# Loading attention's values of steps 5 to 54 through ScalarE's DMA queue in a decoder layer

### Which function is being tuned?

```python
o, lse = dilated_gather_attention(aq, kcat, vcat, dil, window // dil)   # mixer A, three (window, dilation) pairs
...
past_k = pool_k[page_table].reshape(b, PAST_LEN, B_HEADS, 2, HEAD_DIM)  # mixer B
past_v = pool_v[page_table].reshape(b, PAST_LEN, B_HEADS, B_VDIM)
b_out = diff_head_norm(diff_attention_rows(bq, pos, k_all, v_all, lam), subln_g, lam_init)
```

### What was edited?

ScalarE's program calls its own copy of the value loader. After the copy of key part 0 in step n it issues the values (5 to 54) whose ring tiles the values of step n - 10 have freed. Paged values load their four page numbers into registers of the issuing engine (before, the key load's numbers were used again). The sync queue keeps the keys and values 0 to 4 and 55 to 63.

```diff
+            def page_numbers(queue, seq, c):
+                numbers[seq, c] = nc.values_load_multi_w_load_instructions(
+                    pages[0:1, seq * NPAGE + 4 * c:seq * NPAGE + 4 * c + 4], engines=[queue], min_val=0,
+                    max_val=diff_k.shape[1] - 1)[1]
+
             def load_keys(n):
...
                 if m == 1:
-                    numbers[seq, c] = nc.values_load_multi_w_load_instructions(
...
+                    page_numbers(mybir.EngineType.SP, seq, c)
...
-            def load_values(v):
+            def load_values(v, eng=eng):
                 u, m, s, c = value_step(v)
                 seq = sequence(u, s)
+                if m == 1:
+                    page_numbers(mybir.EngineType.SP if eng is nc.sync else mybir.EngineType.Activation, seq, c)
...
             for n in range(AHEAD, STEPS):
                 load_keys(n)
-                if n - LAG >= AHEAD:
-                    load_values(n - LAG)
...
-        def attend_scalar():
+        def attend_scalar(load_values):
...
                 evacuate(n, 0)
+                for k in range(AHEAD, STEPS - LAG):
+                    if freed_steps(value_step, k) == v:
+                        load_values(k, eng)
                 if v >= 0 and v % UNIT < 4:
                     copy_weights(v)
...
-            attend_scalar()
+            _, load_values = attend_loads()
+            attend_scalar(load_values)
```

More of the change, by code:

```diff
@@ L2172, in load_keys @@
                 if m == 1:
-                    numbers[seq, c] = nc.values_load_multi_w_load_instructions(
-                        pages[0:1, seq * NPAGE + 4 * c:seq * NPAGE + 4 * c + 4], engines=[mybir.EngineType.SP], min_val=0,
-                        max_val=diff_k.shape[1] - 1)[1]
+                    page_numbers(mybir.EngineType.SP, seq, c)
                 free = freed_steps(key_step, n)
```

### What did one profiled run look like?

One profiled execution on the slowest core, in us unless ns is written; L12 is line 12 of the kernel. 1 busy time (PEld: TensorE's weight loads), 2 busy tenths in 40 slices (PEclk: granted clock), 3 DMA queues, 4 the chain that ended last, 5 costly groups with the idle time before them and its releaser, 6 DMA issues.

```text
span 1446.1 us, 27725 instructions
## 1 busy us (share of the span) xinstructions
PE 1377.4 (95%) x10683; PEld 1157.2 (80%) x10683; DVE 938.2 (65%) x1685; ACT 556.9 (39%) x1103; POOL 244.1 (17%) x269
## 2 busy tenths in 40 slices
PE   3999989999999999998999999999999999999997
PEld 3788988899998878884666666667889988899986
DVE  1322483599965656545656656658899975799848
ACT  3421343044542422124455444444554431345520
POOL 1000220155500000001110111000054400455200
PEclk9999999999999999999999999999999999999999
DMA  9998254143333133356799999994123324333431
GB/s 283 371 378 319 74 161 146 30 117 89 94 119 109 34 128 106 119 194 226 255 356 376 338 371 334 370 382 128 52 73 89 106 84 131 95 88 91 130 117 66
DMA packets 183021, 257.75 MB, mean 178 GB/s; under 512 B 11419, under 2 KB 103329, under 8 KB 182890
## 3 DMA queue, kind: packets, MB, share of 16 engines
q1 hardware_dynamic: 182890, 255.97, 52.8%
HBM read 248.05 MB, written 7.88 MB: 177 GB/s over the span
## 4 chain that ended last, share of the span: by engine, by line
PE 62%; issue 21%; DVE 7%; DMA 4%; SPq 2%; ACT 2%; POOL 1%; DVEq 0%; ACTq 0%; POOLq 0%
PE ps L1242 18%; PE ps L596 15%; PE ps L2281 6%; PE ps L340 6%; PE ps L2293 3%; PE ps L2347 3%; DVE ring_lo L1234 3%; PE ps L600 2%; DMA ring_raw<-in_ffn_w_in_dram 2%; PE ps L1630 2%; DMA wada<-in_w_ada_dram 2%; PE ps L2374 1%; SPq L2212 1%; PE ps L324 1%; PE ps L2391 1%
## 5 line engine op out<-in xcount | busy, mean ns | idle before, releaser
L1234 DVE TENSOR_TENSOR ring_lo<-ring_raw,ring_hi 128x512 fp32r<-128x512 f32 x293 | 267.4, 946 | 66.8 <-ACT ring_hi L1222 63.3
L1222 ACT ACTIVATE ring_hi<-ring_raw 128x512 fp32r<-128x512 f32 x326 | 187.6, 620 | 163.2 <-DMA ring_raw<-in_ffn_w_out_dram 94.2
L596 PE MATMUL ps<-ring_hi,f 128*128 128x512 f32 x704 | 217.1, 390 | 0.0
L1242 PE MATMUL ps<-hhi,ring_hi 128*128 128x288 f32 x588 | 174.8, 297 | 6.4 <-DVE last_lo L1234 2.4
L1242 PE MATMUL ps<-hlo,ring_hi 128*128 128x288 f32 x588 | 173.2, 295 | 0.0
L596 PEld LDWEIGHTS ps<-ring_hi,f 128*128 128x128 f32 x704 | 131.8, 188 | 27.0
L2281 PEld LDWEIGHTS ps<-ident,k_ring 128*128 128x128 f32 x832 | 89.7, 141 | 59.9 <-issue 37.1
L596 PE MATMUL ps<-ring_lo,f 128*128 128x512 f32 x352 | 137.0, 389 | 0.0
L1242 PE MATMUL ps<-hhi,ring_lo 128*128 128x288 f32 x456 | 134.3, 294 | 0.0
L2281 PE MATMUL ps<-ident,k_ring 128*128 128x128 f32 x832 | 121.7, 283 | 5.3 <-ACT KC L2494 2.5
L1242 PE MATMUL ps<-sumhi,ring_hi 128*128 128x288 f32 x396 | 118.6, 299 | 7.2 <-DVE tmp L1449 4.7
(11 more groups left out here) (295 smaller groups left out, 2814.0 us busy)
## 6 DMA issues: line engine op xcount, KB each, us to landing
wada<-in_w_ada_dram SPq DMA_DIRECT2D x18, 2048.0 KB, 14.2
ring_raw<-in_ffn_w_in_dram SPq DMA_DIRECT2D x140, 256.0 KB, 3.0
k_ring<-in_cache_diff_k_dram SPq DMA_DIRECT2D x128, 256.0 KB, 4.3
ring_raw<-in_ffn_w_out_dram SPq DMA_DIRECT2D x88, 256.0 KB, 3.3
v_rest<-in_cache_diff_v_dram SPq DMA_DIRECT2D x72, 256.0 KB, 4.9
k_ring<-in_cache_win_k_dram SPq DMA_DIRECT2D x16, 768.0 KB, 6.6
w<-in_w_qkv_dram SPq DMA_DIRECT2D x21, 512.0 KB, 3.7
w<-in_ffn_w_in_dram SPq DMA_DIRECT2D x18, 512.0 KB, 8.0
```

The source lines that it names most:

```text
L596: m = nc.tensor.matmul(ps[:, bank, :], x, w, start=(first and n == 0), stop=(last and n == 2), skip_group_check=True)
L1222: eng.activation(hi_of(g, i)[:], raw_of(g, i)[:], ACT.Copy).then_inc(sem("g_hi"), 1)
L1234: eng.tensor_tensor(lo_of(g, i)[:], raw_of(g, i)[:], hi_of(g, i)[:].bitcast(F32), ALU.subtract).then_inc(sem("g_lo"), 1)
L1242: m = nc.tensor.matmul(ps[:, bank, 0:TH], w, x, start=(first and n == 0), stop=(last and n == 2), skip_group_check=True)
```

### How fast was the old version?

| | before |
|---|---|
| median of 3 runs (lowest to highest) | 1445.9 us (1445.44 to 1446.72) |
| profiled execution: its time, its span | 1447.9 us, 1446.1 us |
| TensorE busy | 1377.4 us, 95% |
| VectorE busy | 938.2 us, 65% |
| ScalarE busy | 556.9 us, 39% |
| one DMA queue of the kernel | 255.97 MB, 52.8% of 16 engines' span |
| 800 to 840 us (attention): TensorE, VectorE, ScalarE busy | 38.28, 24.58, 19.84 us |
| the same 40 us: DMA share, GB/s, granted clock | 0.98, 359, 1.00 |

### What happened to the run time?

New time over old: 1.0402, so slower.

The kernel became slower: 1503.95 us (median of 8 runs, 1500.35 to 1507.7) against 1446.18 us, a ratio of 1.0402 with a 95% interval of 1.0384 to 1.042, or 57.8 us more. The profiled execution took 1503.76 us, its span is 1502.0 us.

What follows compares the result with a forecast made beforehand. The prediction took TensorE as attention's limit, soon waiting on ScalarE's copies. It added 31 us for paged-value steps and 4 us for end reloads, +35 us, giving 1481 us, range 1457 to 1506.

Steps and rivals of the forecast that it cites:

- The limit: Attention: TensorE busy 38.28 of 40 us (800 to 840 us), no DMA wait there, so a second queue shortens nothing.
- absorbed in the idle half: Attention: ScalarE busy only half the stage, so issue delays are absorbed, 1445 us; within 0.2% was given 0.04.
- The length on ScalarE: Each of 24 paged-value steps: number load 0.98 us with asserts plus four issues 1.88 us, about 2.9 us.
- The slack: Weight-copying paged steps: of 2.9 us, 0.77 and 0.31 us are free, so TensorE waits 1.8 us in each.
- the prediction's sum: The 24 paged-value steps in attention: 12 x 1.8 + 12 x 0.8 = 31 us.
- the prediction's 0.8 us each: Twelve paged steps without weight copies: second key copy late, 2.9 - 1.35 - 0.78 = 0.8 us each.
- Window values: 26 attention steps: one transfer issue of about 0.43 us each fits into the 0.77 us, so no cost.
- The end: Eight late steps: sync queue reloads numbers, 8 x 0.98 us ahead of output projection's weights; 4 us counted.
- the sum of 35 us: Whole kernel: 31 us from paged-value steps plus 4 us from number reloads at the end, +35 us.
- the loop's term: Attention loop: delays behind ScalarE's paged-value issues in 24 steps, 31 us; window values add nothing.

### Why was the prediction right, and what it undersized?

The main cause: with paged values issued through ScalarE, ScalarE's sequencer is occupied for 3.3 us between its first key copy of a step and the copies that TensorE waits for next, in the 24 steps that issue paged values (the paged steps). This is shown, not argued: with all transfers left on the sync queue, and ScalarE only loading unused page numbers for 3.5 us in the same places, the kernel took 1493.93 us, 48.6 us more than the kernel before, where the change took 57.8 us more. With 1.3 us there it took 1449.86 us, 4.5 us more.

**The limit.** The prediction held that TensorE's step and its hand-overs with ScalarE bound attention, and that no value load was late, so the second queue had nothing to win. That was right: in the changed kernel no wait of TensorE inside the loop is for a transfer, and the loop only lost. The Trainium skill, in "DMA: Bandwidth & Descriptors", section "Issuing engines are not separate DMA queues", states that transfers of all issuing engines run on the same 16 DMA engines, and that starting them from several engines saves only the sequencer time of starting them. The traces agree: the two queues together move the 255.97 MB that one moved before, nothing became faster by it, and the sequencer time was taken from an engine that had it to spare and given to one that did not.

**Busy share is not room.** ScalarE was busy 20 of 40 us in attention, and still had no place for 3.3 us at once. The prediction named "absorbed in the idle half" as its strongest rival; it fell, because the idle time lies in pieces: in the 24 paged steps of the kernel before, the copy that TensorE needs next began 0.65 to 2.08 us after the first key copy.

**The length on ScalarE: 2.9 us estimated, 3.33 us measured.** The durations carried over from the sync engine were right (0.15 us for a register operation, 1.83 instead of 1.88 us for the four issues with what lies between them). Left out were the gaps of about 0.03 us around the register operations and their asserts, the register instructions ahead of the first issue, and 0.10 us ahead of the weight copy.

**The slack: read from the wrong steps.** The prediction took it from a step without a paged value load, where the weight copy came 0.77 us after the key copy and 0.31 us before TensorE needed it, and got 1.8 us for a weight-copying step. In six of the twelve weight-copying steps that the change hits, TensorE was already waiting for the weight copy, by 0.2 to 0.34 us, and none of the twelve had slack: in the kernel with unused numbers, the four in steps 17 to 20, at a granted clock of 1.00, grew by 2.65, 2.07, 2.86 and 2.04 us, and their weight copies began later after the key copy by 2.65, 2.07, 2.87 and 2.04. Steps 14 to 22 there, eight of them paged, lost 14.2 us in all; the prediction's sum gives 31 / 3 = 10.4 us. For the paged steps that copy no weights the prediction's 0.8 us each was nearer: 12.5 us in all instead of 9.6.

**The clock: not in the sum.** In the three stretches of the loop that hold the paged steps (14 to 22, 30 to 38 and 46 to 54), 50.3 us longer in all, TensorE was busy 15.2 us more for the same work, at a granted clock of 0.91 instead of 1.00. What of it reaches the end is less, since slow work also fills waits. In the changed kernel the delays of the 12 weight copies (against the first key copy, and compared with the kernel before) add up to 26.56 us, and their steps grew by 36.94. The 10.4 us beyond lie in seven steps, all with a granted clock of 0.70 to 0.90; the other five, three of them at 0.85 to 0.87, grew by just their delay. In the kernel with unused numbers the delays add up to 28.3 us and the growth to 31.3; the 3.0 us beyond lie in the two steps below full clock (0.80 and 0.78). So, read from the traces, the clock took about 10 of the 57.8 us. With the 12.5 us of the paged steps that copy no weights, this makes up the 49.4 us of the 24 steps, and nothing is left over for a competition of the two queues; the prediction said 31 us for them.

**Window values.** The prediction said that 26 steps issue one window transfer each, which fits into the gap and costs nothing. There are 20 such steps, six of which issue two; in the changed kernel they hold 1.1 us more in all, so the cost was right. With the window values alone moved, without the slowed steps, the kernel took 1456.52 us, 11.2 us more, and TensorE waited 9.3 us for later key pages, which the prediction had not seen.

**The end.** The prediction counted 4 of the 8 us of number reloads on the sync queue. Most were paid: behind the loop the trace shows 7.9 us more than before (5.3 us more than the longest end of a kernel without reloads), and with the reloads left out the kernel took 1496.63 us, 7.3 us less. The reloads delay the last values, for which TensorE waits 4.6 us in all, and then the output projection's weights: VectorE waits for them in program order, and its next result, the scaled attention output On, is what TensorE waits 6.0 us for (1.5 without the reloads, 1.7 before).

So the direction, both places and the mechanism held; the sum of 35 us was too small because the loop's term measured 50 us instead of 31 and the end's 5 to 8 instead of 4. The measured time lay 2 us inside the upper end of the range, so the range held only narrowly.

### What carries over to other kernels?

Before an issue is moved to a compute engine, count its whole sequencer length (number loads, register operations, each issue and the gaps between) and set it against the shortest gap between two hand-overs in the very steps where it will stand, not against the engine's busy share. An engine that waits for a semaphore half of the time is not free if what it does next is waited for. When a load leaves a queue, look at what its numbers were shared with: the copy that stayed behind began to reload them, ahead of the transfers that end the stage.

### What did the runs show of the hardware?

In step 18 after the change, a load of four page numbers and four issues took 3.33 us on ScalarE, from the start of the copy ahead of them to the start of the next copy; only the first instruction, of 0.31 us, ran beside that copy.

The granted clock fell within single steps, behind waits of TensorE for a weight copy. These are windows of steps 17, 18 and 19 after the change (length, busy times, granted clock, DMA share, GB/s):

```profile
733.48:742.20 8.72, 6.03 (x68) 3.74 (x66) 3.32 (x13) 2.16 (x7) 0.61 (x3) 0.80 0.54 188
742.20:748.42 6.22, 3.99 (x59) 2.81 (x58) 2.18 (x9) 1.91 (x7) 1.80 (x7) 1.00 0.56 183
748.42:756.74 8.32, 5.39 (x57) 3.80 (x56) 2.29 (x9) 2.13 (x7) 0.00 (x0) 0.70 0.55 182
```

Step 17 holds a wait of TensorE of 2.69 us and step 19 one of 2.93 us, each followed by value products that took 1.51 instead of 0.86 us for 24 matrix instructions. Over those of step 17 (739.21 to 740.72 us) the granted clock was 0.50, which is 1.2 GHz, the lower of its two levels; step 18, with a wait of 2.23 us, kept the full clock of 2.4 GHz. The length of the wait does not decide it alone: in the kernel that only loads unused page numbers, steps 17 and 19 hold waits of 2.66 and 3.12 us, and both kept the full clock. Why they differ was not tried.

With the window values alone on the second queue, two of them issued at once at a DMA share of 1.01, the key pages around them landed after 7.2 us in the median and 11.1 at the longest, against 5.3 and 6.6 us in the kernel before.
